# Encoder block on eight cores: maxima spread straight from a column, pairs normalised in the last head, first square sums on VectorE, ones-matmuls later, weights rounded ahead of silu

### Which function is being tuned?

```python
D_MODEL, SEQ, N_META, N_HEADS, HEAD_DIM = 1024, 2048, 16, 8, 64
POOL_WINDOWS, D_FF, CONV_WIDTH = (2, 4, 8, 16), 2688, 3

z = rmsnorm(h, norm1_g[l]) @ w_in[l]                  # q, k, v, f_logit, u
F = jnp.cumsum(jax.nn.log_sigmoid(f_logit), axis=1)
s = q @ k.T * HEAD_DIM ** -0.5                        # for each head
p = softmax(where(causal, s + F[t] - F[s], NEG_BIG))
a = p @ v
pool = (trailing_mean(u_g, w) - u_g) @ w_pool[g]      # for each window w, times pool_scale
h = h + concat([a, pool]) @ w_out[l]
up = causal_dwconv(rmsnorm(h, norm2_g[l]) @ w_up[l], conv_w[l], conv_b[l])
gate, val = up[..., :D_FF], up[..., D_FF:]
h = h + (silu(gate) * val) @ w_down[l]
y = rmsnorm(h, normf_g)[:, N_META:]
```

### Which lines change?

- The spread of a head's maxima takes the reduced column itself, broadcast, as the weights of three matmuls against a negated identity; the two VectorE instructions that built a diagonal are gone, and the low row of the shift is subtracted from the high row without a copy between. The maxima of the next head start a tile later and are packed closer, and turn and spread stand one tile earlier.
- The outputs of a head go straight to their place in `cat32` and the sums to a row of their own, one head later at tile 4, and three pairs are normalised in the last head at tiles 1, 2 and 4.
- The sums of the core's own squares are added on VectorE instead of GpSimd, and all value weights' low parts are made on VectorE.
- The ones-matmul of block 0 moves from ahead of the last own unit to its middle; those of blocks 1 and 7 move two units and one unit later.
- In the mix, VectorE makes two low parts of weights fewer before the squares are all added; in an MLP step ScalarE rounds the weights in another order around silu.
- Early output weights are split one a head instead of two at a time.

```diff
...
+STATS_AFTER = {0: 3, BLOCKS - 2: 2}
 STAGING = (0, 2, 3, 4, 5)
...
+OUT_EARLY = {3: AT["pool", 0], 4: AT["out", 0], 5: AT["out", 1], 6: AT["out", 2]}
 WIDTH = {"v": KT // 2 * VH, "pool": GROUPS * P}
...
-    return (i < FIRST or i >= LATE) and STREAM[i] not in (("v", 2), ("v", 3))
+    return i < FIRST or i >= LATE
...
-MAX_HALVES = [[x for x in range(NS) if 1 + x * 21 // NS == half] for half in range(2 * NS)]
-TURN_AT, SPREAD_AT = 12, 14
+MAX_HALVES = [[x for x in range(NS) if 3 + x * 18 // NS == half] for half in range(2 * NS)]
+TURN_AT, SPREAD_AT = 11, 13
...
-COPY_AT = {0: (1, 4), 1: (2, 4), 2: (4, 1), 3: (4, 4), 4: (6, 1), 5: (6, 4), 6: (7, 4)}
-INV_AT = {0: (3, NS - 1), 1: (5, NS - 1), 2: (7, 1)}
-RECIP_AT = [6, 8, 10, 13, 15, 16]
-RECIPS = len(RECIP_AT)
+COPY_TILE = 4
+RECIP_AT = [(4, 12), (4, 14), (4, 15), (5, 12), (5, 14), (5, 15), (6, 12), (6, 14), (6, 15), (7, 0), (7, 1), (7, 2)]
+RECIPS = len(RECIP_AT) // 2
+NORM_TILE = {1: 0, 2: 1, 4: 2}
 CAT_ORDER = [0, 1, 2, 4, 5, 6, 7, 3]
 HALF = D // 2
 AHEAD = 6
+LOWS_BY_MIX = 6
...
+FIRST_TURN, FIRST_SPREAD = (3, 2), (3, 5)
...
-        ones, minus, tri = sb("ones", [P, P]), sb("minus", [P, P]), sb("tri", [P, P])
+        ones, minus_ident, tri = sb("ones", [P, P]), sb("minus_ident", [P, P]), sb("tri", [P, P])
...
+        def sum_row(h):
+            return h % 4 * 32
...
-            for i in range(AT["u", 3], AT["v", 2]):
+            for i in range(AT["u", 3], FIRST):
                 load_weights(i)
             load_x(1)
-            for i in range(AT["v", 2], FIRST):
-                load_weights(i)
...
-            add_squares(own_sq, UN, 0)
+            pool.wait_ge(add_done, 3)
             add_squares(x_sq, block_cols(0)[1], 1)
-            split_lo(AT["v", 2])
-            split_lo(AT["v", 3])
...
+                if h in OUT_EARLY:
+                    split_lo(OUT_EARLY[h])
+                    pool.wait_ge(*lo_sem(OUT_EARLY[h]))
                 key_lo(h)
-                if h in OUT_EARLY:
-                    for i in OUT_EARLY[h]:
-                        split_lo(i)
-                    pool.wait_ge(*lo_sem(OUT_EARLY[h][-1]))
...
-                row = 64 + 32 * (h % 2)
+                row = sum_row(h)
                 act.wait_ge(pv_done, NS * (h + 1))
-                if h >= 2:
-                    act.wait_ge(norm_done, h // 2)
-                else:
-                    act.wait_ge(sums_set, 1)
-                nc.scalar.activation(o_sb[rows, :], o_ps[h % 2][0:HD, 0:QN], ACT.Copy).then_inc(o_copied, 1)
-                nc.scalar.activation(sums[row:row + 1, :], o_ps[h % 2][HD:VD, 0:QN], ACT.Copy).then_inc(o_copied, 1)
+                act.wait_ge(sums_set, 1)
+                nc.scalar.activation(cat32[rows, h // 2, :], o_ps[h % 2][0:HD, 0:QN], ACT.Copy).then_inc(o_copied, 1)
+                nc.scalar.activation(sums[row:row + 1, h // 4, :], o_ps[h % 2][HD:VD, 0:QN], ACT.Copy) \
+                    .then_inc(o_copied, 1)
...
             own_hi(1)
             split_hi(1)
+            split_hi(AT["q", 2])
             squares(own_sq, own_raw, UN, 0)
-            for i in range(AT["q", 2], AT["u", 2]):
+            for i in range(AT["q", 3], AT["u", 2]):
                 split_hi(i)
...
                 x_hi(b + 1)
+                early = 2 if b in STATS_AFTER else 0
+                values_out(b, part=range(early))
                 root(rstd[:, xs(b + 1)[0]], b + 2)
-                values_out(b)
+                values_out(b, part=range(early, 6))
             values_out(BLOCKS - 1, query_hi)
...
-                    for done in COPY_AT:
-                        if COPY_AT[done] == (h, n):
-                            copy_o(done)
-                    if h + 1 in OUT_EARLY and n in (8, 10):
-                        split_hi(OUT_EARLY[h + 1][(n - 8) // 2])
+                    if h and n == COPY_TILE:
+                        copy_o(h - 1)
+                    if h + 2 in OUT_EARLY and n == 14:
+                        split_hi(OUT_EARLY[h + 2])
                     if h == 1 and n >= 8 and n < 8 + GROUPS:
                         g = n - 8
                         act.wait_ge(d_done, g + 1)
                         nc.scalar.activation(by_set(dd.hi[:, g, :]), by_set(u32[:, g, :], REACH), ACT.Copy).then_inc(dhi_done, 1)
                     if h == HEADS - 1:
-                        if n == 2:
+                        if n == 3:
                             act.wait_ge(klo_done, HEADS)
-                        if 2 <= n < 5:
-                            cat_split(n - 2)
+                        if 3 <= n < 6:
...
+            for i in step_splits(0)[:1]:
+                split_hi(i)
             for j in range(FT):
-                ahead = step_splits(j)
-                for i in ahead[:1]:
+                for i in step_splits(j)[1:]:
                     split_hi(i)
                 s = j % 2
                 act.wait_ge(conv_done[0], j + 1)
                 nc.scalar.activation(cv[0][s][:, :], cv[0][s][:, :], ACT.Silu).then_inc(silu_done, 1)
-                for i in ahead[1:]:
+                for i in step_splits(j + 1)[:1] if j + 1 < FT else []:
                     split_hi(i)
                 act.wait_ge(prod_done, j + 1)
...
                                         ALU.max).then_inc(top_done, 1)
-                dve.wait_ge(top_done, h + 1)
-                nc.vector.tensor_tensor(diag[:, 0:2 * P].rearrange("p (t c) -> p t c", t=2),
-                                        ident[:, :].rearrange("p (t c) -> p t c", t=1).to_broadcast([P, 2, P]),
-                                        top[:, 0:2].rearrange("p (t c) -> p t c", c=1).to_broadcast([P, 2, P]),
-                                        ALU.mult).then_inc(diag_done, 1)
-                nc.vector.tensor_scalar(diag[:, 2 * P:QN], ident[:, P - REST:P], top[:, 2:3], None, ALU.mult) \
-                    .then_inc(diag_done, 1)
             def shifts(h):
                 _, hi, lo = head_rows(h)
                 dve.wait_ge(spread_done, h + 1)
-                nc.vector.tensor_copy(shift_hi[lo:lo + 1, :], turn_ps[lo:lo + 1, 0:QN]).then_inc(shift_step, 1)
                 nc.vector.tensor_copy(Q2[hi:hi + 1, h, :], turn_ps[hi:hi + 1, 0:QN]).then_inc(shift_done, 1)
-                dve.wait_ge(shift_step, h + 1)
-                nc.vector.tensor_tensor(Q2[lo:lo + 1, h, :], turn_ps[lo:lo + 1, 0:QN],
-                                        shift_hi[lo:lo + 1, :].bitcast(F32), ALU.subtract).then_inc(shift_done, 1)
-
-            def reciprocals(p, x, n=1):
-
-                dve.wait_ge(o_copied, 4 * (p + 1))
-                part = slice(x * QN // RECIPS, (x + n) * QN // RECIPS)
-                nc.vector.reciprocal(sums[64:P, part], sums[64:P, part]).then_inc(recip_done, n)
+                dve.wait_ge(shift_done, 2 * h + 1)
+                nc.vector.tensor_tensor(Q2[lo:lo + 1, h, :], turn_ps[hi:hi + 1, 0:QN],
+                                        Q2[hi:hi + 1, h, :].bitcast(F32), ALU.subtract).then_inc(shift_done, 1)
+
+            def reciprocals(x):
+
+                part = slice(x % RECIPS * QN // RECIPS, (x % RECIPS + 1) * QN // RECIPS)
+                if x < RECIPS:
+                    dve.wait_ge(o_copied, 2 * 4)
+                    nc.vector.reciprocal(sums[:, 0, part], sums[:, 0, part]).then_inc(recip_done, 1)
+                else:
+                    dve.wait_ge(o_copied, 2 * 6)
+                    nc.vector.reciprocal(sums[0:64, 1, part], sums[0:64, 1, part]).then_inc(recip_done, 1)
+
+            def last_reciprocals():
+                dve.wait_ge(o_copied, 2 * HEADS)
+                nc.vector.reciprocal(sums[64:P, 1, :], sums[64:P, 1, :]).then_inc(recip_done, 1)
             def normalise(p):
                 dve.wait_ge(sums_spread, p + 1)
-                nc.vector.tensor_tensor(cat32[:, p, :], o_sb[:, :], turn_ps[:, 0:QN], ALU.mult).then_inc(norm_done, 1)
+                nc.vector.tensor_tensor(cat32[:, p, :], cat32[:, p, :], turn_ps[:, 0:QN], ALU.mult).then_inc(norm_done, 1)
...
-            nc.vector.memset(minus[:, :], -1.0).then_inc(ones_set, 1)
             dve.wait_ge(small_landed, 16)
             own_lo(0)
             split_lo(AT["q", 0])
             own_lo(1)
-            for i in range(AT["q", 1], AT["u", 2]):
+            split_lo(AT["q", 1])
+            split_lo(AT["q", 2])
+            dve.wait_ge(sq_done, 1)
+            for step, left in enumerate((4, 2, 1)):
+                if step:
+                    dve.wait_ge(add_done, step)
+                nc.vector.tensor_tensor(own_sq[:, 0:left, :], own_sq[:, 0:left, :], own_sq[:, left:2 * left, :],
+                                        ALU.add).then_inc(add_done, 1)
+            for i in range(AT["q", 3], AT["u", 2]):
                 split_lo(i)
             factor(rstd_own[:, :], UN, 0)
...
             dve.wait_ge(consts, 6)
+            nc.vector.tensor_scalar(minus_ident[:, :], ident[:, :], -1.0, None, ALU.mult).then_inc(ones_set, 1)
             factors(0)
...
```

(128 more changed lines are left out.)

### What does the profiler show before the change?

The page is one execution under the profiler, slowest core; times in us unless marked ns, Lnnn a source line. Parts: engine busy times, 40 slices in busy tenths (PEclk is TensorE's granted clock), DMA queues, the critical chain, the costliest instruction groups (busy, mean ns, idle before and its releaser), DMA issues.

```text
span 596.8 us, 10498 instructions; the slowest of 8 cores (591.4 to 596.8 us)
## 1 busy us (share of the span) xinstructions
PE 551.9 (92%) x4088; PEld 522.0 (87%) x4088; DVE 387.0 (65%) x725; ACT 283.3 (47%) x544; POOL 120.3 (20%) x87
## 2 busy tenths in 40 slices
PE   1989899999999899999888989989999999999984
PEld 1989799999999899888777878989899999999973
DVE  3896715324324625766857674677888889888984
ACT  6654342251351564277765667564334443444333
POOL 0432744220220411335526330000000000000000
PEclk9989899999999999999998999998999999999997
DMA  8935202102012000111411142664445665566511
GB/s 222 306 99 175 71 2 71 51 21 71 7 65 90 2 1 35 37 37 40 112 28 36 37 121 79 181 207 153 146 146 176 191 192 180 176 181 193 181 45 71
DMA packets 24017, 63.22 MB, mean 106 GB/s; under 512 B 1824, under 2 KB 11168, under 8 KB 23328
## 3 DMA queue, kind: packets, MB, share of 16 engines
q1 hardware_dynamic: 23968, 62.55, 35.0%
HBM read 57.27 MB, written 1.05 MB: 98 GB/s over the span
## 4 chain that ended last, share of the span: by engine, by line
PE 46%; DVE 26%; issue 8%; ACT 7%; POOL 2%; DMA 1%; DVEq 0%; ACTq 0%
PE bank L1304 15%; PE bank L1234 14%; DVE cv L1174 7%; PE bank L1386 6%; DVE slot_v_lo L875 5%; DVE slot_k_lo L875 4%; DVE cv L1171 3%; PE bank L1376 2%; PE bank L1335 2%; ACT slot_v_hi L643 2%; PE bank L1377 2%; ACT slot_k_hi L643 2%; POOL x_sq L518 2%; DVE cv L1195 1%; DVE up L1161 1%
## 5 line engine op out<-in xcount | busy, mean ns | idle before, releaser
L1304 PE MATMUL bank<-WV_hi,xT_hi 128*128 128x260 f32 x272 | 79.1, 291 | 0.9 <-POOL WV_lo L509 0.9
L718 ACT ACTIVATE prob<-bank,gate 128x260 f32<-128x260 f32 (+3 forms) x136 | 56.1, 425 | 47.3 <-PE bank L1377 27.3
L1304 PE MATMUL bank<-WV_hi,xT_lo 128*128 128x260 f32 x272 | 77.7, 286 | 0.0
L1304 PE MATMUL bank<-WV_lo,xT_hi 128*128 128x260 f32 x272 | 77.4, 285 | 0.0
L1234 PE MATMUL bank<-xT_hi,WK_hi 128*128 128x256 f32 (+1 forms) x256 | 73.1, 286 | 0.0
L1234 PE MATMUL bank<-xT_lo,WK_hi 128*128 128x256 f32 (+1 forms) x256 | 72.3, 282 | 0.0
L1234 PE MATMUL bank<-xT_hi,WK_lo 128*128 128x256 f32 (+1 forms) x256 | 72.0, 281 | 0.0
L1386 PE MATMUL bank<-prob,V 128*65 128x260 f32 (+3 forms) x272 | 69.4, 339 | 2.2 <-ACT sums L731 2.2
L518 POOL TENSOR_TENSOR x_sq<-x_sq 128x1024 f32<-128x1024 f32 (+5 forms) x24 | 36.3, 1514 | 104.4 <-ACT x_sq L649 103.2
L1304 PEld LDWEIGHTS bank<-WV_hi,xT_hi 128*128 128x128 f32 x272 | 51.9, 191 | 1.2 <-POOL WV_lo L509 1.0
L1304 PEld LDWEIGHTS bank<-WV_lo,xT_hi 128*128 128x128 f32 x272 | 51.9, 191 | 0.2
(11 more groups left out here) (208 smaller groups left out, 1622.0 us busy)
## 6 DMA issues: line engine op xcount, KB each, us to landing
raw_late<-in_w_gate SPq DMA_DIRECT2D x21, 512.0 KB, 3.6
raw_late<-in_w_value SPq DMA_DIRECT2D x21, 512.0 KB, 4.8
raw_late<-in_w_down SPq DMA_DIRECT2D x21, 512.0 KB, 3.5
x_raw<-in_xb SPq DMA_DIRECT2D x7, 1024.0 KB, 5.7
K<-K SPq DMA_DIRECT2D x8, 516.0 KB, 4.2
raw_late<-in_w_out SPq DMA_DIRECT2D x5, 512.0 KB, 6.3
raw_first<-in_w_v SPq DMA_DIRECT2D x3, 520.0 KB, 6.5
raw_first<-in_w_q SPq DMA_DIRECT2D x3, 512.0 KB, 11.4
```

The source lines that it names most:

```text
L718: nc.scalar.activation(prob[s % PROBS][:, c0:QN], score_ps[s % 3][:, c0:QN], ACT.Exp, scale=SCALE, bias=gate[:, n, h:h + 1]).then_inc(exp_ ...
L1304: mm = nc.tensor.matmul(v_ps[v % 4][:, 0:VH], xT.part(a)[:, k, f0:f0 + P], WV.part(c)[:, w0:w0 + VH], start=k == 0 and y == 0, stop=k == K ...
```

### How fast was the old version?

| | |
|---|---|
| time, median of 3 | 594.43 us (593.82 to 638.02) |
| the profiled execution | 598.51 us, its span 596.8 us; cores 591.4 to 596.8 us |
| granted TensorE clock, all cores | 0.979 to 0.991 |
| TensorE matmul busy | 551.9 us, 92% of the span |
| VectorE / ScalarE / GpSimd busy | 387.0 / 283.3 / 120.3 us |

### Did it help?

The kernel now needs 3.3% less time.

The changed kernel takes 574.48 us (median of 4 runs, 573.65 to 576.18) against 594.7 us for the kernel before: a ratio of 0.9668, 95% interval [0.9638, 0.9699]. The profiled execution of the changed kernel took 573.65 us, its span is 571.8 us. Ratios go by undisturbed executions alone: in a few executions one or both of the chip's two dies show a lower clock and take several per cent longer.

The account below looks back on a forecast made before the run. The prediction took TensorE, busy 92% of the span, to bound the kernel. Waits won of 13.2 us less costs of 6.7 us gave a net 6.5 us: 594.4 - 6.5 = 587.9 us, range 582.5 to 593.5.

Parts of the forecast that it names:

- TensorE bounds the kernel, and what can be won are its waits: Whole kernel: TensorE is busy 92% of the span, and nothing else refills its waits because every engine keeps program order.
- The new rounding order around silu gives a few tenths: MLP: the order only spares VectorE some waiting, so it gives at most a few tenths of a us.
- The diagonal's 5.0 us fall by 4: Heads: with two VectorE instructions gone between reduction and spread, 4 of TensorE's 5.0 us wait over seven heads go.
- Output copies 2.2 us and shift rows 1.5 of 1.9 us: Heads: output copies no longer wait for a normalisation, saving 2.2 us on the sums and about 1.5 on shift rows.
- Added squares, 3.5 of 4.5 us: Start and blocks: later ones-matmuls and earlier own sums clear about 3.5 of 4.5 us of waits in three places.
- The mix, 2 of 2.4 us: Mix: two low parts of 1.2 us each leave the path to the last square sum, winning 2 us of its wait.
- Costs of 6.7 us: Across the kernel: own sums 2.4 us, maxima and turn 2, spread matmuls 1.5, last head's chained normalisations 0.8; together 6.7 us.
- Nothing on the clock: Whole kernel: the forecast's sum had no term for a change in TensorE's granted clock.
- The rival named for a slower end: Each head's first ten tiles: TensorE waits for fuller VectorE, about 1 us a head; start loses 3; about 598 us; no separate chance.

### Why was the prediction wrong: the waits left out, the costs that did not come, and the clock?

The main cause of the 20.2 us (594.7 to 574.5) is that TensorE, which bounds the kernel, stands still 16.8 us less (on the median core 26.1 instead of 42.9 us with no matmul running), and that less half clock (1.2 GHz instead of 2.4) follows: the lost clock falls from 7.7 to 2.0 us, another 5.7 us. These two are more than the time gained, because matmul work in the heads grew by 1.4 us and because half clock also falls on time in which TensorE stands still. By part, from kernels with one part put back: the heads' part 9.9 us (584.35 us), ScalarE's order around silu 5.8 us (580.31 us), the start and the blocks 4.6 us (579.1 us). These medians add up to 20.3 us. The ratios, each against executions of the kernel before made with it, are the fairer measure: 8.8, 4.9 and 3.9 us of 19.7, which leaves about 2 us for the changes in the mix and for what the parts do to each other. Some 2 us of each of the first two parts (2.3 and 1.7) lie at the first up tiles of the MLP, where TensorE waits longer.

The steps of the prediction, which summed 13.2 us of waits won against 6.7 us of costs to a net of 6.5 us and named 587.9 us, in a range of 582.5 to 593.5:

- *TensorE bounds the kernel, and what can be won are its waits.* Right. Its busy time fell only from 551.9 to 545.1 us on the slowest cores, no more than the lost clock fell there (12.5 to 3.4 us).
- *The new rounding order around silu gives a few tenths, because TensorE is busy 156.67 of 160 us in the MLP.* This step failed, and it is the largest miss among the waits: with the old order put back alone the kernel took 580.31 us, 5.8 us more. The stretch that was read ended at 560 us, and said nothing of the end of the stage. VectorE stood 0.76 us in each step of 8.59 us, waiting for weights that ScalarE rounded only after its silu, ran 7.4 us behind TensorE from the third step on, and at 580 us TensorE waited 3.3 us for the last hidden part but one. That wait stands in the same view of TensorE's waits from which the others were taken, and was left out of the sum.
- *The diagonal's 5.0 us fall by 4.* The whole 5.0 us went. But the reason given, two VectorE instructions fewer, is less than half of it: with the diagonal kept and turn, spread and the rest between the heads as in the changed kernel, the wait was 1.9 us.
- *Output copies 2.2 us and shift rows 1.5 of 1.9 us.* Right: the first is gone, and of the second 0.2 us are left. Two more waits of the heads, 1.1 us for the folded maximum and 1.1 us ahead of the matmuls that spread the sums, were not counted. In the changed kernel the second is gone and the first has become 2.3 us.
- *Added squares, 3.5 of 4.5 us.* All 4.5 us went.
- *The mix, 2 of 2.4 us.* The wait of 2.4 us went, but one of 1.6 us for the third scaled up tile stands behind it; before it was 0.2. The change had moved two low parts of weights, 1.2 us each, from ahead of the square sum to between the first and the second scaled up tile, so part of the wait moved with them. On the median core the time with no matmul there fell from 2.6 to 1.4 us, so this term was too large; it was not put to a run alone.
- *Costs of 6.7 us.* This step failed too: they were much too high. The own sums on VectorE were charged 2.4 us; TensorE's waits for VectorE in the start rose from 14.3 to 15.1 us on the slowest core, while on the median core the time with no matmul in the own projections fell from 2.7 to 1.9 us. The closer packing of the maxima was charged 2 us; TensorE's transposes of the folded maximum wait 1.2 us more. The chained normalisations were charged 0.8 us; the last head has no gap for them at all. The three matmuls of a spread were charged 1.5 us; they take 6.2 us over the eight heads where the single matmul took 5.6. Matmul time in the heads did rise, from 107.8 us on the cores with full clock there to 109.2, but with the single matmul put back it is 109.5, so the spreads are not what raised it, and what did is not shown.
- *Nothing on the clock.* This term was missing. The kernel before had 23 stretches at half clock over its eight cores outside the tail, the changed one 2, and each began during or just after 1.4 to 3.3 us in which TensorE stood still. That they follow from the gaps is shown for one of them: with ScalarE's old order six of eight cores showed a granted clock of 0.79 behind the gap at the end of the MLP, and with that gap filled by matmuls that nobody reads none did. The Trainium skill, "TensorE: Matmul & The Clock Gate", section "What's actually happening", puts it as a gate whose default is throttled, where "activity releases the throttle"; that run agrees.

The rival named for a slower end, VectorE fuller in the first ten tiles of a head, did not come: the waits on folded maxima are 2.3 us in all, and 0.3 us each in six of seven cases.

What stays open: why the transfer of a value weight lands 1 us or more later in the first step of the MLP when the diagonal is put back, so that TensorE's gap there is 2.0 to 3.4 us instead of 1.3 to 1.6; what raised the matmul time in the heads; and what the mix part gives alone.

### What carries over to other kernels?

Sum every wait of the bounding engine that a change could touch, also at the very end of a stage, and look how far the feeding engine (here VectorE) runs behind: a constant lag that leaves each hand-over only 0.1 to 0.4 us of room, as here, can show as a wait only when the stage ends. Count a removed gap of TensorE at more than its length where half clock follows it, here 5.7 us of clock on 16.8 us of gaps. And charge a new cost in full only where the engine that pays it has no idle time ahead of the next wait.

### What did the runs show of the hardware that I had not expected?

Single gaps of 1.4 us, and pairs of gaps of 0.9 to 1.3 us in close succession, were followed by a stretch of 3.4 or 6.8 us at 1.2 GHz, and the same gap in the same kernel brings it on some cores and not on others: of eight cores with ScalarE's old order, with gaps of 1.8 to 1.9 us on four and 3.0 to 3.1 us on four, the first four and two of the others fell to half clock within 1.5 us of its end. So the cost of a gap differs between cores. In the kernel before, the rest of the MLP took 167.0 us on the three cores that kept the full clock behind the same gap of 3.2 to 3.3 us, and up to 169.7 us on the others; the slowest core had five such stretches outside the tail, the most of all.
